# Retention in eight half-head units with a carried state, interleaved with the next unit's projections

**Profiler page.** The page is one execution under the profiler, slowest core; times in us unless marked ns, Lnnn a source line. Parts: engine busy times, 40 slices in busy tenths (PEclk is TensorE's granted clock), DMA queues, the critical chain, the costliest instruction groups (busy, mean ns, idle before and its releaser), DMA issues.

```text
span 2751.8 us, 34959 instructions
## 1 busy us (share of the span) xinstructions
PE 2578.5 (94%) x11394; PEld 2103.1 (76%) x11394; DVE 1377.9 (50%) x2143; ACT 543.2 (20%) x987; POOL 973.7 (35%) x1604
## 2 busy tenths in 40 slices
PE   2999888599999999999989999997999999999999
PEld 2787777478888878887858888885778888888887
DVE  5636666546444444444367677777463333332223
ACT  3200111112000000000146666664120000000001
POOL 0432222514444434444322222224064433444430
PEclk7899999899999999999999999997999999999999
DMA  7233333431222222222120111113221111111111
GB/s 277 80 105 97 92 98 107 128 110 62 85 76 83 88 65 79 86 79 69 39 86 26 44 31 43 31 39 105 75 62 54 47 52 46 46 46 53 47 36 61
DMA packets 216925, 201.88 MB, mean 73 GB/s; under 512 B 5994, under 2 KB 165892, under 8 KB 216708
## 3 DMA queue, kind: packets, MB, share of 16 engines
q1 hardware_dynamic: 202708, 164.13, 19.5%
q10 hardware_dynamic: 14128, 36.70, 3.7%
HBM read 179.84 MB, written 20.97 MB: 73 GB/s over the span
## 4 chain that ended last, share of the span: by engine, by line
PE 84%; DVE 9%; DMA 3%; issue 2%; ACT 1%; POOL 1%; SPq 0%; DVEq 0%; ACTq 0%; POOLq 0%
PE psG L566 25%; PE psG L571 25%; PE psG L572 25%; PE psM L819 1%; DVE n_t L1344 1%; PE psG L860 1%; DMA o_stg<-o_spill 1%; PE psO L566 1%; DVE h_lo L1336 1%; PE psZ L849 1%; DMA w_raw<-in_ev_w_in 1%; DVE r_w L1497 1%; PE psO L571 1%; PE psO L572 1%; DVE r_wp L1271 1%
## 5 line engine op out<-in xcount | busy, mean ns | idle before, releaser
L566 PE MATMUL psG<-h_hi,w_split 128*128 128x512 f32 x2496 | 993.5, 398 | 52.1 <-DVE h_lo L1271 33.6
L571 PE MATMUL psG<-h_lo,w_split 128*128 128x512 f32 x2496 | 981.7, 393 | 0.0
L572 PE MATMUL psG<-h_hi,w_split 128*128 128x512 f32 x2496 | 980.8, 393 | 0.0
L544 POOL TENSOR_SCALAR w_split<-w_raw 128x256 fp32r<-128x256 f32 x800 | 368.8, 487 | 1703.5 <-PE psG L566 554.2
L548 POOL TENSOR_TENSOR w_split<-w_raw,w_split 128x256 fp32r<-128x256 f32 x800 | 613.1, 797 | 0.0
L566 PEld LDWEIGHTS psG<-h_hi,w_split 128*128 128x128 f32 x2496 | 474.6, 190 | 169.8 <-issue 34.4
L572 PEld LDWEIGHTS psG<-h_hi,w_split 128*128 128x128 f32 x2496 | 474.3, 190 | 101.2
L571 PEld LDWEIGHTS psG<-h_lo,w_split 128*128 128x128 f32 x2496 | 475.4, 190 | 97.8 <-issue 2.4
L1547 DVE TENSOR_TENSOR hid<-sil,psG 128x512 f32<-128x512 f32 x88 | 60.6, 688 | 720.4 <-PE psG L572 717.8
L1563 DVE SCALAR_TENSOR_TENSOR xT<-psG,mod,xT 128x512 f32<-128x512 f32 x352 | 259.7, 748 | 171.6 <-PE psG L572 171.4
L950 ACT ACTIVATE sil<-psG 128x512 f32<-128x512 f32 x88 | 52.5, 599 | 1307.1 <-PE psG L572 1307.1
(11 more groups left out here) (160 smaller groups left out, 2103.2 us busy)
## 6 DMA issues: line engine op xcount, KB each, us to landing
ada_raw<-in_ada_w SPq DMA_DIRECT2D x80, 512.0 KB, 4.0
w_raw<-in_ffn_w_gate SPq DMA_DIRECT2D x44, 512.0 KB, 3.9
w_raw<-in_ffn_w_up SPq DMA_DIRECT2D x44, 512.0 KB, 3.9
w_raw<-in_ffn_w_down SPq DMA_DIRECT2D x44, 512.0 KB, 3.5
w_raw<-in_ev_w_in SPq DMA_DIRECT2D x28, 512.0 KB, 5.1
w_raw<-in_od_w_qkv SPq DMA_DIRECT2D x24, 512.0 KB, 3.8
ada_first<-in_ada_w SPq DMA_DIRECT2D x4, 2048.0 KB, 13.0
x_spill<-xT ACTq DMA_DIRECT2D x2, 4096.0 KB, 16.2
```

The source lines that it names most:

```text
L544: nc.gpsimd.tensor_scalar(slot[:, 0, part], raw[:, part], 1.0, 1.0, ALU.mult, ALU.mult).then_inc(hi_done, 1)
L566: mm = nc.tensor.matmul(o, st[0], mv[0], start=first, stop=False, **kw)
L571: nc.tensor.matmul(o, st[0], mv[1], start=False, stop=False, **kw)
L572: return nc.tensor.matmul(o, st[1], mv[0], start=False, stop=end, **kw)
```

**Old kernel.**

| | us |
|---|---|
| time before, median (lowest to highest of 3) | 2750.29 (2749.25 to 2760.8) |
| the profiled execution: span | 2751.8 |
| TensorE busy with matmuls | 2578.5 (94%) |
| VectorE busy | 1377.9 (50%) |
| GpSimd busy | 973.7 (35%) |
| ScalarE busy | 543.2 (20%) |
| chain that ended last, share of TensorE | 84% |

**Task.**

```python
def retention(q, k, v):                    # 4 heads, CHUNK = 64
    log_g = jnp.log1p(-jnp.exp2(-5.0 - jnp.arange(h)))
    intra_dec = jnp.exp(jnp.abs(idx[:, None] - idx[None, :])[None] * log_g[:, None, None])
    q_dec = jnp.exp((idx + 1.0)[None, :] * log_g[:, None])
    k_dec = jnp.exp((CHUNK - 1.0 - idx)[None, :] * log_g[:, None])
    chunk_dec = jnp.exp(CHUNK * log_g)
    ...
    scores = jnp.einsum('bnihd,bnjhd->bnhij', qc, kc) * intra_dec
    o_intra = jnp.einsum('bnhij,bnjhd->bnihd', scores, vc)
    kv = jnp.einsum('bnjhd,hj,bnjhe->bnhde', kc, k_dec, vc)
    # scan: state * chunk_dec + kv_i, with prev the state ahead of each chunk
    o_inter = jnp.einsum('bnihd,hi,bnhde->bnihe', qc, q_dec, prev)
    return o_intra + o_inter

def even_mixer(h, w_in, conv_w, ret_norm_g, w_out):
    b_gate, c_gate, u, q, k, v, g = jnp.split(h @ w_in, cuts, axis=-1)
    a_out = short_gated_conv(b_gate, c_gate, u, conv_w)
    q, k = rotary(q), rotary(k) * RET_HEAD_DIM ** -0.5
    r = silu(g) * rms_norm(retention(q, k, v), ret_norm_g)
    return jnp.concatenate([a_out, r], axis=-1) @ w_out
```

**Patch.** A head is worked on in two units, one per half of 512 positions, and there are eight such units. In a unit the four blocks of keys of the same half are multiplied as before; the second unit of a head no longer multiplies with the four blocks of keys of the first half. Instead the first unit builds a state of 128 by 128 from decayed keys and values, and the second multiplies it with decayed queries (`inter`). The projections of q, k and v of the next unit are cut into halves and lie between the tiles of a unit (`ret_fill`); in the last unit three steps of the output projection lie there. Several high parts are now copied by ScalarE, where VectorE did it. The convolution's and the retention's outputs are split into high and low before they are stored, and one load for each half and part brings them back straight into the operands of the output projection; the last head's output stays on the chip. The loops over heads and over the two convolution turns are written out, and the modulation pieces are spread anew.

```diff
...
-    ("ret", 4, dict(slab=4, step=8, misc=6, ada=8)),
+    ("ret", 1, dict(slab=16, step=32, misc=len(RET_MISC), ada=32)),
...
-        WINDOW = {"conv": (6,) * 6, "ret": (4,) * 4, "out0": (4, 4, 4, 4, 5, 6, 7, 8), "ffn0": (6,) * 6,
+        WINDOW = {"conv": (6,) * 6, "ret": (6,) * 4 + (4,) * 12, "out0": (4, 4, 4, 4, 5, 6, 7, 8), "ffn0": (6,) * 6,
...
-                     "ret": {0: (0, 1), 1: (2, 3), 2: (4, 5), 3: (6, 7)},
+                     "ret": {1: (0, 1), 5: (2, 3), 6: (4,), 7: (5,), 8: (6,), 9: (7, 8, 9, 10, 11), 10: (12,), 11: (13,),
+                             12: (14,), 13: (15, 16, 17, 18, 19), 14: (20,), 15: (21,)},
+                     "out0": {0: (22,), 1: (23, 24, 25, 26, 27), 2: (28,), 3: (29, 30, 31)},
...
                         if phase == "out0" and s == 4:
-
-                            pool.wait_ge(r_on, ONE + 4 * RET_HEADS)
+                            pool.wait_ge(r_z, RT * UNITS)
+                        if phase == "out0" and s == 5:
+                            pool.wait_ge(r_pv, RT * UNITS)
+                        if phase == "out0" and s == 7:
+                            pool.wait_ge(r_olo, UNITS)
                             for h in range(NH):
-                                pool.wait_ge(o_stored[h], ONE + 16 * KT)
+                                pool.wait_ge(ret_stored[h], 32 * (RET_HEADS - 1))
...
+            def ret_piece(u, kind, part):
+
+                i, h = divmod(u, NH)
+                s = 4 * u + kind
+                proj("ret", 0, s, 4 * i + kind, h, hT, part=part)
+                if part == 1 and h == 1:
+                    used("ret", 0, s)
...
+            def k_turn(u):
+
+                pe.wait_ge(rot, 6 * u + 6)
+                misc("ret", 0, RET_MISC.index(("k", u)), [lambda j=j: nc.tensor.transpose(
+                    psM[:, H - P - P * j:H - P * j], r_t[:, P * j:P * j + P], ident) for j in range(RT)])
+
+            def state(u):
+
+                pe.wait_ge(kn_lo, u // 2 + 1)
+                pe.wait_ge(misc_read, RM("v", u))
+                misc("ret", 0, RET_MISC.index(("s", u)), [lambda j=j: three(
+                    psM[:, 0:P], [q[:, RT - 1 - j, :] for q in r_kn], [q[:, j, :] for q in r_v[u % 2]], j == 0, j == RT - 1)
+                    for j in range(RT)])
+
+            def scores(u, t):
+
+                n = RT * u + t
+                if t == 0:
+                    pe.wait_ge(qk_lo, 2 * u + 2)
+                three(psZ[:, n % 2, P * t:], [q[:, P * t:P * t + P] for q in r_k[u % 2]],
+                      [q[:, P * t:] for q in r_q[u % 2]], True, True).then_inc(r_z, 1)
+
+            def o_free(u):
+
+                if u:
+                    pe.wait_ge(r_ocp, 2 * u - 1)
...
+            def inter(u):
+
+                pe.wait_ge(qd_lo, u // 2 + 1)
+                pe.wait_ge(misc_read, RM("s", u - 1))
+                o_free(u)
+                three(psO[:], [q[:] for q in r_s], [q[:] for q in r_qd], True, False, skip_group_check=True)
+
+            def pv(u, t):
+
+                n = RT * u + t
+                pe.wait_ge(r_wst, ONE + 3 * n + 3)
+                if t == 0:
+                    pe.wait_ge(misc_read, RM("v", u))
+                    if u % 2 == 0:
+                        o_free(u)
+                wt = r_wp[:, n % RPAR]
+                three(psO[:, P * t:], [q[:, t, :] for q in r_v[u % 2]], [wt[:, q, P * t:] for q in range(2)],
+                      t == 0 and u % 2 == 0, t == RT - 1, skip_group_check=True).then_inc(r_pv, 1)
+
+            def ret_stat(u):
+
+                pe.wait_ge(r_ocp, 2 * u + 2)
+                misc("ret", 0, RET_MISC.index(("stat", u)), [lambda: nc.tensor.matmul(
+                    psM[:], ones_head, r_osq[:], start=True, stop=True)])
+
+            def out_piece(phase, h, m, part=None):
+
+                def ready(k):
+                    if phase == "out0":
+                        if k == 0:
+                            pe.wait_ge(m_back[h], 32)
+                        if k == KT - 1:
+                            pe.wait_ge(r_olo, UNITS - 1 + h)
+                    else:
+                        pe.wait_ge(o_ready, 8 * h + k + 1)
+                proj(phase, 0, 8 * h + m, m, h, hT, part=part, ready=ready if m == 0 else None)
+
+            def ret_fill(u, n):
+
+                if u + 1 < UNITS:
+                    ret_piece(u + 1, n // 2, n % 2)
+                else:
+                    out_piece("out0", 0, n // 2, n % 2)
...
+            def ret_phase(u):
+
+                ret_piece(u, 3, 0)
+                ret_piece(u, 3, 1)
+                scores(u, 0)
+                scores(u, 1)
+                if u % 2 == 0:
+                    k_turn(u)
+                ret_fill(u, 0)
+                if u % 2:
+                    inter(u)
+                pv(u, 0)
+                scores(u, 2)
+                ret_fill(u, 1)
+                pv(u, 1)
+                scores(u, 3)
+                ret_fill(u, 2)
+                if u % 2 == 0:
+                    state(u)
+                pv(u, 2)
+                ret_fill(u, 3)
+                if u + 1 < UNITS:
+                    v_turn(u + 1)
+                pv(u, 3)
+                ret_fill(u, 4)
+                ret_stat(u)
+                ret_fill(u, 5)
+                ada_group("ret", 0)(u, RET_MISC.index(("ada", u)))
+
+            ret_piece(0, 0, 0)
+            ret_piece(0, 0, 1)
+            ret_piece(0, 1, 0)
+            ret_piece(0, 1, 1)
+            v_turn(0)
+            ret_piece(0, 2, 0)
+            ret_piece(0, 2, 1)
+            for u in range(UNITS):
+                ret_phase(u)
...
+            def out_proj(phase, norm, begun=0):
                 for h in range(NH):
                     for m in range(KT):
-                        proj(phase, 0, 8 * h + m, m, h, hT,
-                             ready=(lambda k, h=h: pe.wait_ge(o_ready, 16 * l + 8 * h + k + 1)) if m == 0 else None)
+                        if h == 0 and m < begun:
+                            continue
...
                         if h == 1:
...
+            def decays(i):
+
+                act.dma_start(decay[:], a["decay"][i][:, 0:H + 4]).then_inc(decay_in, 16)
+                act.dma_start(q_dec[:], a["decay"][i][0:1, 0:H].to_broadcast((P, H))).then_inc(decay_in, 16)
...
+            def out_high(u):
+
+                i, h = divmod(u, NH)
+                act.wait_ge(r_on, 2 * u + 2)
+                if u < UNITS - 2:
+                    if u:
+                        act.wait_ge(ret_stored[1 - h], 32 * ((u + 1) // 2))
+                    fn(r_oh[:], r_o32[:], ACT.Copy).then_inc(r_ohi, 1)
+                    act.wait_ge(r_ohi, u + 1)
+                    act.dma_start(m_dram[0][4 + i, :, half(h)], r_oh[:].bitcast(F32)).then_inc(ret_stored[h], 16)
+                else:
+                    fn(hT[0][:, KT - 1, half(h)], r_o32[:], ACT.Copy).then_inc(r_ohi, 1)
...
+            def m_reload(h):
+
+                act.wait_ge(conv_stored[h], 32 * 4)
+                act.wait_ge(ret_stored[h], 32 * (RET_HEADS - 1))
+                for q in range(2):
+                    act.dma_start(hT[q][:, 0:KT - 1, half(h)].bitcast(F32), m_dram[q][0:KT - 1, :, half(h)].rearrange("k p t -> p k t")).then_inc(m_back[h], 16)
+
+            def x_reload(m):
+
+                act.dma_start(xT[:, m:m + 4], x_dram[m:m + 4].rearrange("k p t -> p k t")).then_inc(x_back, 16)
...
                         V.tensor_tensor(ob[h][:], yb[h][:], psG[:, bank("conv", s)], ALU.mult).then_inc(bank_read[bank("conv", s)], 1)
+                        bank_wait(dve, "conv", i, s)
+                        if f:
+                            dve.wait_ge(conv_stored[h], 32 * f)
+                        split([q[:] for q in ob_sp[h]], ob[h][:], ob_hi, n + 1, ob_lo)
                 ada_cols("conv", i, 0, ada_cols_of("conv", i, 0))
-            loop(dve, 2, conv)
+            conv(0)
+            conv(1)
 
 
...
+            def rotate(u, m):
...
+                dve.wait_ge(qk_lo, r)
+                if m == 0 and h == 1:
+                    dve.wait_ge(kn_lo, u // 2 + 1)
+                if m == 1 and h == 1:
+                    dve.wait_ge(qd_lo, u // 2 + 1)
+                V.tensor_tensor(r_t[:], ps, cs, ALU.mult).then_inc(rot, 1)
+                V.tensor_tensor(r_u[0:64], ps[64:128], sn[64:128], ALU.mult).then_inc(rot, 1)
+                V.tensor_tensor(r_u[64:128], ps[0:64], sn[0:64], ALU.mult).then_inc(bank_read[b], 1)
+                dve.wait_ge(rot, 3 * r + 2)
+                bank_wait(dve, "ret", 0, 4 * u + 1 + m)
+                V.tensor_tensor(r_t[:], r_t[:], r_u[:], ALU.add).then_inc(rot, 1)
...
+            def qk_low(u, m):
+
+                r = 2 * u + m
+                hi, lo = (r_q, r_k)[m][u % 2]
+                dve.wait_ge(qk_hi, r + 1)
+                V.tensor_tensor(lo[:], r_t[:], hi[:].bitcast(F32), ALU.subtract).then_inc(qk_lo, 1)
...
+            def q_decayed(u):
+
+                dve.wait_ge(rot, 3 * (2 * u) + 3)
```

(215 more changed lines are left out.)

213 lines of the change are left out of this document (93 added, 120 removed).

**Forecast.** The prediction took TensorE to bound the stage, not tightly. Savings of 74 us over four heads and 21 us from the reload summed to 95 us, shaded to 90 us, giving 2660 us, between 2638 and 2692 us.

**Outcome.** The kernel now needs 3.2% less time.

The changed kernel took 2670.24 us (median of 4 executions, 2665.52 to 2677.03), the kernel before 2755.55 us on the same chip. The ratio is 0.9683, with a 95% interval from 0.9643 to 0.9723, so 87 us of 2755.55 are gone (2755.55 x 0.0317, which is 1 less the ratio). The predicted time was 2660 us.

What follows compares the result with a forecast made beforehand.

Steps and rivals of the forecast that it cites:

- What bounds the stage: Retention stage: TensorE bounds it, but not tightly, with about 55 us of TensorE per head after the change and VectorE nearly as close.
- The time per head: Retention heads: 58 us each instead of 76.5 us, so 18.5 us saved per head and 74 us over four heads.
- the size of a projection: Retention head: a projection takes 5.08 us, as in the convolution, so the eight projections of a head take 41 us.
- The smaller matmuls: Retention head: state, inter product, transposes, statistics and modulation sums add an estimated 7 us of TensorE.
- The work left out: Retention head: score and value tiles fall from 11.5 us to 6.4 us on TensorE, weights from 19.1 to about 10.6 us on VectorE.
- VectorE's total: Retention head: VectorE's 50.00 us fall to 42 to 45 us, plus gaps between dependent operations.
- The reload: Between last head and output projection: it leaves the path but for some 5 us of waiting, saving 21 us.
- The sum: Whole change: the savings of the heads and the reload add up to 95 us.
- the shading to 90 us: Whole change: 95 us lowered to 90 us for the fine-grained interleaving and each unit's chain between three engines.
- The way to the other side: Weight stream: modulation pieces in SyncE's queue hold back each of 16 slabs, losing 144 us, about 2800 us; chance of slower 0.03.

**Why the prediction was right in its sum and wrong in some sizes.**

The main cause of the measured gain is that TensorE no longer waits, nor falls to half clock, between the retention's tiles, because projections of the next unit lie there. With all projections made ahead of the tiles and nothing else undone, the kernel took 2712.88 us against 2670.24 us, a head took 75.2 us against 60.8 us (76.5 us before the change), and the stage from the end of the convolution to the second statistics of the next normalisation (431.5 us before, 338.7 us after) grew by 55 us, where the change had taken 93 us off. That undid somewhat more than the change had done, since the kernel before already had three of the four parts of the gate's projection between its tiles, so 55 us is the upper end. The other parts cost the stage 22.8 us (the dropped tiles' work put back without use) and 32.2 us (the outputs loaded back only after the last unit, whose tiles then lie unfilled); if the parts simply add up, 38 us of the 93 are left for the interleaving, which is an estimate. All three undone together cost the stage 117 us.

- **What bounds the stage.** The prediction took TensorE as the bound, not tightly. After the change it is the bound: busy for 59 of 60.8 us in a head, at a granted clock of 1.00. The prediction added up the new head's work at full clock and allowed 3 us of waits, without saying that the waits and the lower clock (0.91) of the old head would go; they went, and that is most of the gain.
- **The time per head.** The prediction took 58 us a head, 18.5 us saved. Measured are about 60.9 us, against a mean of 77.6 us before: the four heads lay between 216.2 and 526.4 us, 310.2 us, and now lie between 214.3 and 474.4 us, of which three projections of the output, 16.4 us, have to be taken off, so 243.7 us, 66.5 us less. The step that failed is the size of a projection: it was read as 24 in a window of 122.00 us, 5.08 us each, but the convolution ends at 215.2 us and that window ran to 226 us and began inside the convolution. Successive matmuls of 512 columns start 0.2275 us apart at full clock, so a projection of 24 takes 5.46 us, and eight of them 43.7 us instead of 41 us. The smaller matmuls, put at 7 us, come to some 8.5 us by difference (59 less 43.7 and less 6.8 us for the 30 matmuls' worth of tile columns), and the waits to 1.8 us instead of 3 us.
- **The work left out.** The prediction took 11.5 us less 6.4 us of tile columns per head from TensorE, and 19.1 us less 10.6 us of weights from VectorE. VectorE's weights measured 11.5 us. With the dropped work put back without use, TensorE was busy for 64.7 us a head instead of 59, so 5.7 us where the prediction had 5.1 us; the stage grew by 22.8 us, and VectorE's extra 7 us a head were hidden. VectorE's total was put at 42 to 45 us a head and measured 44.4 to 46.6 us.
- **The reload.** The prediction saved 21 us of a gap of 26.5 us. From the last statistics of the last head to the end of the output projection there were 114.7 us before (526.4 to 641.1 us), 27 us more than 16 projections of 5.46 us take, and 72.2 us after (474.4 to 546.6 us), 1 us more than the 13 projections left; so some 26 us went, and the 5 us of waiting for the last unit's output that the prediction kept did not come. How this splits is less sure: with the load put back behind the last unit and that unit's tiles left unfilled the stage grew by 32 us in the profile but the median by only 11 us; with the early load kept and only the last unit's tiles left unfilled the stage grew by 16 us.
- **The sum.** 95 us were summed and shaded to 90 us. The stage gave 92.8 us, with too much counted for the heads (74 us, measured 66.5 us) and too little for the gap (21 us, measured 26 us). That the two errors nearly cancel is luck, and so in part is that the shading to 90 us, which had a reason and no sum behind it, met the time. Of the 92.8 us the profiled spans show 88.1 us (2751.8 less 2663.7), because the rest of the kernel took some 5 us more in this execution: behind the stage, where the instructions did not change, it was 2111.5 us against 2105.1 us, and between 2092.0 and 2114.7 us in the seven kernels profiled. The ratio of the timed executions gives 87 us.
- **The way to the other side.** The prediction feared that slabs held back by modulation pieces in SyncE's queue would cost up to 144 us. It did not happen: the waits for split weights in the stage fell from 5.2 us to none that the list shows.

What the clock did is read from the rows. In the kernel before, TensorE waited 24 times for weights in the stage (23.6 us) and its granted clock was 0.93 over 431.50 us; after the change it waited 7.4 us in all and had 1.00. With the projections ahead of the tiles it idled 38.9 us, the clock was 0.93 again, and the same matmuls were busy 23.6 us longer: on 31.5 us of added idle time the lower clock put three quarters as much again. The Trainium skill, in "TensorE: Matmul & The Clock Gate", section "What's actually happening", says that the throttled state is the default and that activity releases it; the trace agrees, with 2.08 us for a pair of statistics matmuls just after four waits of 1.0 to 1.4 us and 1.02 us without them.

**What to carry to other kernels.**

Where a chain between engines leaves TensorE waiting a microsecond or two at each of many small tiles, cut independent matmul work into pieces of about that length (here 2.7 us, half a projection) and put them between the tiles; the gain is the waits and the half clock that follows them. Here up to 55 of the stage's 93 us came back when this was undone, against about 23 us for leaving out 2048 of 4608 tile columns a head. Less work alone did little: without the interleaving a head took 75.2 us, with those columns still left out, and 76.5 us before, where three parts of the gate's projection lay between the tiles. Count the lower clock with the waits: where only the last unit's tiles were left unfilled, 9.2 us of idle time brought 6.9 us of longer busy time. Take the rate of an instruction from the distance between successive starts, not from a window divided by a count whose ends were guessed.

**What the hardware showed that was not expected.**

Matmuls of 512 columns with fp32r operands, each with a weight load of its own (11374 of both in the changed kernel), start 0.2275 us apart at the granted clock of 1.00, and 0.427 us apart at half clock; the first three rows are of the former, the last three of the latter (granted clock 0.50 from 735 to 737 us, just after a wait of 4.27 us). The Trainium skill, in "TensorE: Matmul & The Clock Gate", section "Wait — 56ns, not 53.3ns?", gives 426.7 ns for the cold state and 215.7 ns for the warm one; the cold figure agrees, the warm one is 12 ns below what these rows show, and the measurement decides.

```profile
204.67 0.39 PE L606 MATMUL psG<-h_hi,w_split 128*128 128x512 f32 x1
204.90 0.39 PE L611 MATMUL psG<-h_lo,w_split 128*128 128x512 f32 x1
205.13 0.39 PE L612 MATMUL psG<-h_hi,w_split 128*128 128x512 f32 x1
...
735.12 0.63 PE L611 MATMUL psG<-hid_lo,w_split 128*128 128x512 f32 x1
735.54 0.63 PE L612 MATMUL psG<-hid_hi,w_split 128*128 128x512 f32 x1
735.97 0.63 PE L606 MATMUL psG<-hid_hi,w_split 128*128 128x512 f32 x1
```

Five waits are left at the first scores of a unit, 1.0 to 1.2 us each. Four of them follow VectorE operations that are stretched while GpSimd splits a slab. The timeline of VectorE ahead of such scores, of GpSimd in the same microseconds, and of VectorE at another unit where GpSimd did nothing:

```profile
264.90 1.22 DVE L1714 SCALAR_TENSOR_TENSOR r_o<-r_osb,vecB,r_r 128x512 f32<-128x512 f32 x1
266.15 1.11 DVE L1717 TENSOR_TENSOR r_o<-r_o,sg 128x512 f32<-128x512 f32 x1
267.18 1.21 DVE L1664 TENSOR_TENSOR r_k<-r_t,r_k 128x512 fp32r<-128x512 f32 x1
```

```profile
263.69 4.16 POOL L589 TENSOR_TENSOR w_split<-w_raw,w_split 128x256 fp32r<-128x256 f32 x4
```

```profile
356.88 0.75 DVE L1714 SCALAR_TENSOR_TENSOR r_o<-r_osb,vecB,r_r 128x512 f32<-128x512 f32 x1
357.66 0.69 DVE L1717 TENSOR_TENSOR r_o<-r_o,sg 128x512 f32<-128x512 f32 x1
358.27 0.68 DVE L1664 TENSOR_TENSOR r_k<-r_t,r_k 128x512 fp32r<-128x512 f32 x1
```

Three operations of 0.68 to 0.75 us take 1.11 to 1.22 us there. The same holds over the whole stage: the product with the gate (L1717) took 1.11 us in the four units in which GpSimd's subtraction ran beside it and 0.69 us in the four in which it did not. The fifth wait, 1.0 us at 359.0 us, comes right after the unstretched operations of the last fence, so it has another cause, which stays open. The Trainium skill, in "SBUF — State Buffer", section "Who interferes with whom", says that a VectorE instruction with two inputs from SBUF contends with a GpSimd instruction that reads SBUF; the rows agree, since all three read two tensors from SBUF and GpSimd's subtraction reads it too. No run here took GpSimd's work away, so that cause is read from the rows and not tried.
